# Three 16-row pieces of a projection with high and low rows in one stationary tile

**Profile.** The page is one execution under the profiler, slowest core; times in us unless marked ns, Lnnn a source line. Parts: engine busy times, 40 slices in busy tenths (PEclk is TensorE's granted clock), DMA queues, the critical chain, the costliest instruction groups (busy, mean ns, idle before and its releaser), DMA issues.

```text
span 2385.6 us, 52289 instructions
## 1 busy us (share of the span) xinstructions
PE 2295.3 (96%) x22135; PEld 2173.2 (91%) x22135; DVE 1898.3 (80%) x2189; ACT 1713.9 (72%) x2414; POOL 292.7 (12%) x224
## 2 busy tenths in 40 slices
PE   7999999989995799999999999999999999999997
PEld 5778988979684799999999999999999999999997
DVE  5626666547435899998999989999899998999985
ACT  7324545367432688888888888888888888888885
POOL 3321222234310000000000000000000000000000
PEclk9999999999998899999999999999999999999999
DMA  4112111241335799999999999999999999999993
GB/s 132 36 64 86 47 48 48 80 137 64 136 103 194 253 365 353 377 351 366 368 353 371 359 362 372 351 370 359 357 378 352 370 359 351 382 354 367 362 346 132
DMA packets 337886, 633.06 MB, mean 265 GB/s; under 512 B 12653, under 2 KB 66061, under 8 KB 337525
## 3 DMA queue, kind: packets, MB, share of 16 engines
q1 hardware_dynamic: 330132, 611.99, 72.0%
q0 software_dynamic: 7520, 17.73, 3.8%
HBM read 603.72 MB, written 25.89 MB: 264 GB/s over the span
## 4 chain that ended last, share of the span: by engine, by line
PE 87%; issue 4%; DVE 4%; ACT 2%; DMA 1%; POOL 1%; POOLq 0%; ACTq 0%; DVEq 0%; SPq 0%
PE ps L2069 41%; PE ps L2093 20%; PE ps L697 5%; PE ps L1738 4%; PE ps L790 4%; PE ps L719 4%; PE ps L1352 2%; PE ps L767 2%; PE ps L736 1%; PE ps L2105 1%; PE ps L1336 1%; PE ps L755 1%; PE ps L2044 1%; PE ps L1763 1%; POOL w_lo L596 0%
## 5 line engine op out<-in xcount | busy, mean ns | idle before, releaser
L2227 DVE TENSOR_TENSOR wlo<-raw,whi 128x2048 bf16<-128x2048 f32 (+1 forms) x436 | 963.1, 2222 | 50.6 <-ACT whi L2133 46.6
L2133 ACT ACTIVATE whi<-raw 128x2048 fp32r<-128x2048 f32 (+1 forms) x436 | 804.9, 1859 | 35.1 <-PE ps L2093 35.1
L2069 PE MATMUL ps<-xx,whi 128*128 128x264 f32 x4512 | 594.4, 287 | 4.7 <-DVE xx L2278 4.7
L2069 PEld LDWEIGHTS ps<-xx,whi 128*128 128x128 f32 x4512 | 560.2, 189 | 4.9 <-DVE xx L2278 4.9
L2093 PE MATMUL ps<-hx,whi 128*128 128x264 f32 x2256 | 300.7, 288 | 0.0
L2069 PE MATMUL ps<-xb,wlo 128*128 128x132 bf16 x4512 | 296.8, 220 | 0.0
L2093 PEld LDWEIGHTS ps<-hx,whi 128*128 128x128 f32 x2256 | 281.9, 188 | 0.0
L2069 PEld LDWEIGHTS ps<-xb,wlo 128*128 128x128 bf16 x4512 | 266.4, 97 | 7.2
L2227 DVE TENSOR_TENSOR wlo_last<-raw,whi_last 128x2048 bf16<-128x2048 f32 (+1 forms) x108 | 240.4, 2226 | 11.2 <-ACT whi_last L2133 10.8
L2143 ACT ACTIVATE low<-ps 128x264 f32<-128x264 f32 x352 | 137.9, 392 | 114.3 <-PE ps L2069 104.2
L2133 ACT ACTIVATE whi_last<-raw 128x2048 fp32r<-128x2048 f32 (+1 forms) x108 | 201.3, 1864 | 8.7 <-PE ps L2093 8.7
(11 more groups left out here) (254 smaller groups left out, 3545.8 us busy)
## 6 DMA issues: line engine op xcount, KB each, us to landing
raw<-in_w_gate SPq DMA_DIRECT2D x80, 2048.0 KB, 13.1
raw<-in_w_up SPq DMA_DIRECT2D x80, 2048.0 KB, 10.8
raw<-in_w_down SPq DMA_DIRECT2D x64, 2048.0 KB, 11.0
raw<-in_w_down SPq DMA_DIRECT2D x32, 1536.0 KB, 8.2
raw<-in_w_gate SPq DMA_DIRECT2D x16, 1024.0 KB, 9.3
raw<-in_w_up SPq DMA_DIRECT2D x16, 1024.0 KB, 11.8
vw<-in_w_in SPq DMA_DIRECT2D x28, 256.0 KB, 3.0
w<-in_w_in SPq DMA_DIRECT2D x12, 512.0 KB, 5.4
```

Of the source, the lines that this page charges most:

```text
L2069: mm = pe.matmul(banks(b + i)[:, 0:width], w[:, k, i * P:(i + 1) * P], x[:, k], start=(first and k == 0), stop=(not first and k == KD - 1) ...
L2133: nc.scalar.activation(shaped(whi[n % R_SPLIT], u), unit_raw(raw, ex, u), ACT.Copy).then_inc(hi_ready, 1)
L2227: nc.vector.tensor_tensor(shaped(wlo[n % R_SPLIT], u), unit_raw(raw, ex, u), shaped(whi[n % R_SPLIT], u).bitcast(F32), ALU.subtract).then_ ...
```

**Timings so far.**

| | us |
|---|---|
| time, median of 3 runs (lowest, highest) | 2388.43 (2385.47, 2392.14) |
| the profiled execution: time, span | 2387.42, 2385.6 |
| TensorE matmul busy in the span | 2295.3 (96%) |
| VectorE, ScalarE, GpSimd busy | 1898.3, 1713.9, 292.7 |
| fills (line 719), share of the chain that ended last | 4% |
| window 190 to 230 us (first fills): TensorE busy | 39.18 of 40.00 |
| window 230 to 270 us: TensorE, VectorE, ScalarE, GpSimd busy | 38.99, 28.04, 20.81, 10.19 of 40.00 |

**Reference program.**

```python
m = jnp.broadcast_to(meta.astype(x.dtype)[None], (B, N_META, x.shape[-1]))   # N_META = 16
h = jnp.concatenate([m, x], axis=1)
...
h = _rmsnorm(x, g_mix)
z = h @ w_in                                  # (L, 1024) @ (1024, 3600)
...
mv = z[..., OFF_ML_V:OFF_ML_O]                # columns that the changed pieces compute
mo = z[..., OFF_ML_O:OFF_GATES]
```

**Modification.** A tile `hs` holds, for each depth slice, 48 columns: the 16 high meta rows, 16 zeros, the 16 low meta rows. Three GpSimd operations fill it once. Fills 9, 18 and 27 run two passes over each slice: the high weights by all 48 columns, the low weights by the first 16. The bank then has the high rows' sum in rows 0 to 15 and the low rows' part in rows 32 to 47. In the next step ScalarE copies rows 32 to 47 to `fz` behind its two exponentials (`softmax`), and VectorE adds rows 0 to 15 to them behind its two maxima and ahead of `combine`. Fill 0 has three passes as before.

```diff
@@ -364,6 +364,7 @@
     Vm = low_map("Vm", [P, HALF])
     fz = [low_map(f"fz{i}", [P, 256]) for i in range(3)]
     mixS = low_map("mixS", [P, HEADS, P])
+    hs = low_map("hs", [P, KD, 48], F32R)
 
     conv = Map(nc, base, A_Q, A_V)
     zp = conv("zp", [P, G, T + 2])
@@ -385,6 +386,7 @@
     sq_ready, ss_ready, rstd_ready = sem("sq_ready"), sem("ss_ready"), sem("rstd_ready")
     qn_ready, qkT_done, qkT_read = sem("qn_ready"), sem("qkT_done"), sem("qkT_read")
     lam_exp = sem("lam_exp")
+    meta_copied = sem("meta_copied")
     pad_clear = e["pad_clear"]
     act_step, dve_step, pool_step = (e[k] for k in "act_step dve_step pool_step".split())
 
@@ -623,6 +625,9 @@
             low_h(c)
         for u in range(UB, NW):
             low_w(u)
+        nc.gpsimd.memset(hs[:, :, N_META:2 * N_META].bitcast(F32), 0.0)
+        nc.gpsimd.tensor_copy(hs[:, :, 0:N_META], h_hi[:, :, 0:N_META].bitcast(F32))
+        nc.gpsimd.tensor_copy(hs[:, :, 2 * N_META:48], h_lo[:, :, 0:N_META].bitcast(F32))
         for u in range(NW, N_W):
             low_w(u)
         for v in range(3):
@@ -702,6 +707,19 @@
             if 2 <= i < 2 * NZ + 2:
                 turn_qk(i - 2)
 
+        def meta_fill(hb):
+
+            for k in range(KD):
+                v = UB * hb + k // 2
+                if k % 2 == 0:
+                    pe.wait_ge(v_low, v + 1)
+                wh, wl = v_hi[v % NV][:, k % 2, 0:width(hb)], v_lo[v % NV][:, k % 2, 0:width(hb)]
+                terms = [(48, wh), (N_META, wl)]
+                for m, w in terms if k < KD - 1 else terms[::-1]:
+                    mm = pe.matmul(banks(7, m)[:, 0:width(hb)], hs[:, k, 0:m], w, start=(k == 0 and m == 48),
+                                   stop=(k == KD - 1 and m == 48), skip_group_check=True)
+            mm.then_inc(f_done, 1)
+
         def fill(f):
 
             hb, c = divmod(f, NZ)
@@ -709,6 +727,9 @@
                 pe.wait_ge(qkT_read, N_QK)
             else:
                 pe.wait_ge(f_read, f)
+            if c == 0 and f > 0:
+                meta_fill(hb)
+                return
             at = slice(ZCOL[c], ZCOL[c] + ZROWS[c])
             for k in range(KD):
                 v = UB * hb + k // 2
@@ -942,6 +963,13 @@
                 act.wait_ge(mix_stored, 16 * t)
             src = banks(4)[:, 0:HALF].rearrange("p (h t) -> p h t", h=HEADS)[:, :, 0:R]
             nc.scalar.activation(mixS[:, :, 0:R], src, ACT.Copy).then_inc(oT_read, 1)
+
+        def copy_fill(f):
+
+            act.wait_ge(f_done, f + 1)
+            part = banks(7)[2 * N_META:48, :]
+            act.wait_ge(z_stored[f % 3], 16 * (NZ // 3 + f // 3))
+            nc.scalar.activation(fz[f % 3][0:N_META, :], part[:, 0:256], ACT.Copy).then_inc(meta_copied, 1)
 
         def high_q(h):
             nc.scalar.activation(q_hi[:, h], qT[:, h], ACT.Copy).then_inc(q_high, 1)
@@ -994,6 +1022,8 @@
                 high_q(s + 1)
             if s < N:
                 softmax(s)
+            if s - 1 in FILL and FILL[s - 1] % NZ == 0:
+                copy_fill(FILL[s - 1])
             if 2 <= s <= N + 1:
                 read_turned(s - 2)
             if s - 1 in FILL and FILL[s - 1] % NZ == NZ - 1:
@@ -1137,6 +1167,10 @@
             dve.wait_ge(f_done, f + 1)
             if f >= 3:
                 dve.wait_ge(z_stored[f % 3], 16 * (NZ // 3 + f // 3))
+            if f > 0 and f % NZ == 0:
+                dve.wait_ge(meta_copied, f // NZ)
+                nc.vector.tensor_tensor(fz[f % 3][0:R, :], banks(7, R)[:, 0:256], fz[f % 3][0:R, :], ALU.add).then_inc(f_read, 1)
+                return
             if f < NZ:
                 nc.vector.tensor_copy(gz[0:R, f, :], banks(7, R)[:, 256:256 + 16])
             nc.vector.tensor_copy(fz[f % 3][0:R, :], banks(7, R)[:, 0:256]).then_inc(f_read, 1)
@@ -1173,6 +1207,8 @@
                 low_q(s + 1)
             if s < N:
                 maxima(s)
+            if s - 1 in FILL and FILL[s - 1] % NZ == 0:
+                read_fill(FILL[s - 1])
             if s == 0:
                 for x in diffT:
                     nc.vector.memset(x[:], 0.0).then_inc(pad_clear, 1)
@@ -1181,7 +1217,7 @@
                 sum_out(t)
             if 1 <= s <= N:
                 combine(s - 1)
-            if s in FILL:
+            if s in FILL and FILL[s] % NZ != 0:
                 read_fill(FILL[s])
 
         f, li = gt[:, 1::2, :], gt[:, 0::2, :]
```

**Outcome.** Run time stayed within half a per cent, up by 0.18%.

The kernel after the change took 2391.37 us, median of 19 runs (2390.15 to 2393.93), against 2387.63 us for the kernel before on the same chips. The ratio is 1.0018 with a 95% interval of 1.0012 to 1.0024, that is 2.9 to 5.7 us of 2387.6 us: a small loss, clear of the noise. The two medians differ by 3.74 us. The profiled execution took 2391.06 us, its span is 2389.2 us.

What follows compares the result with a forecast made beforehand. TensorE, close to always busy, was taken as the bound, the end moving only with its start after each meta piece. Delays of 1.2, 0.8 and 1.1 us summed to +3.1 us (0.13%): 2391.4 us, range 2386.5 to 2396.

Steps and rivals of the forecast that it cites:

- The bank comes back late, and that outweighs eight matmuls fewer a piece: Three meta pieces: 24 matmuls become 16, at most 2.8 us saved in all; later bank release makes the sum +3.1 us.
- The next fill starts 1.2, 0.8 and 1.1 us late at the three places: TensorE's fill after each meta piece: waits for exponentials, ScalarE's copy and VectorE's add; first start near 242.5 instead of 241.24.
- the exponentials were to end 0.3 us earlier: ScalarE at the first place: without VectorE's copy ahead of the maxima, both exponentials end near 241.6 instead of 241.91.
- The shorter pieces gain only 0.3 us, since they catch up with GpSimd's weight split: Meta pieces: the last two of eight slices need GpSimd's fourth low part, ending at 237.80; pieces end some 0.3 us earlier.
- At the first and third place the gain falls into a wait for `combine`: After the first and third meta piece: the next transpose waits for VectorE's combine at 239.60 anyway, absorbing the 0.3 us gain.
- The strongest way to slower, VectorE held so long that the next transposes wait as well: ScalarE's copy delays VectorE's combine; three places lose a further 2 us each: 2398 us; chance of over 0.3% slower 0.07.
- The set-up on GpSimd costs nothing: GpSimd's three small added operations fit in a gap of 4.19 us and add nothing.

**Why the prediction was right in the main, and where terms were mis-sized.**

The forecast was a small loss, 3.1 us to 2391.4 us; measured were 2391.37 us and a ratio of 1.0018 (1.0012 to 1.0024). That the two times agree to 0.03 us is luck: the forecast stood on 2388.43 us for the kernel before, of which 19 runs gave 2387.63, and the loss was larger, 3.74 us by the medians and 4.25 us by the traces. (2388.43 and 3.1 make 2391.5, besides, and not 2391.4.)

The cause of the loss: the PSUM bank of the three meta pieces (fills 9, 18 and 27) is given back later, because its reading goes through ScalarE's program, where the copy stands behind two exponentials of the next step. At each of the three places TensorE then waits 1.45 us for VectorE's add, 4.35 us in all. With only the copy put ahead of the exponentials, the kernel took 2386.68 us, ratio 0.9994 (0.9985 to 1.0003): the loss was gone. Against a kernel with the two passes but without the low part's copy and add, the next fills begin 1.72, 1.70 and 1.69 us later, 5.11 us in all; the shorter pieces give back 0.86 us of it, which leaves the 4.25.

- *The bank comes back late, and that outweighs eight matmuls fewer a piece.* Right, by these numbers. Moving VectorE's reading a step later in the old kernel, without ScalarE, measured 1.0002 (0.9993 to 1.0011). So neither the later step nor ScalarE as such costs the time, but the copy's place behind the exponentials.
- *The next fill starts 1.2, 0.8 and 1.1 us late at the three places.* Mis-sized: the traces show 1.70, 0.89 and 1.66 us. At the first place the forecast had the fill at 242.5 and the trace has it at 242.94, allowing for the 0.34 us by which the two traces differ already. The largest part, 0.25 us, comes from a step that failed: with VectorE's copy gone from in front of the maxima, the exponentials were to end 0.3 us earlier. They came only 0.06 us earlier, because the first exponential doesn't wait for the maxima alone. It writes a probability buffer that TensorE must first have transposed out for the unit two steps back, and those transposes wait for `combine`, in which VectorE scales and joins two such buffers. The trace gives the transposes as what released the exponential, after 3.08 us. With VectorE's reading moved in the old kernel the maxima also came earlier, and the exponential again waited for the transposes, 3.09 us. A further 0.09 us is the read of the second exponential's sum, which ends at 242.00 in the trace before, where the forecast took the end of the main record, 241.91. The rest is handoffs: from the end of the exponentials to the next fill there is 1.00 us (242.28 to 243.28), of which the copy and the add are 0.37 and 0.41 us; 0.22 us pass between the engines, for which the forecast had only its rounding from 242.4 to 242.5.
- *The shorter pieces gain only 0.3 us, since they catch up with GpSimd's weight split.* Wrong. From the piece's first matmul to the start of the scores behind it there were 2.96 us and are 2.04: the full 0.92 us, with no wait for GpSimd. The prediction waited for the wrong split. GpSimd splits four weight tiles around the piece, but it runs one tile ahead (`low_v(4)` stands before its loop, which starts at `v = NV`, 5). The fourth of them, which ends at 237.80 in the trace before, belongs to the next block of columns; the last two slices need the third. In the kernel after, the fourth begins at 236.85, behind the third, and the matmuls that need the third begin at 237.26, still in time:

```profile
236.85 1.28 POOL L603 TENSOR_TENSOR vw_lo<-vw,vw_hi 128x512 fp32r<-128x512 f32 x1
...
237.26 0.28 PE L719 MATMUL ps<-vw_hi,hs 128*48 128x256 f32 x1
```

- *At the first and third place the gain falls into a wait for `combine`.* Right: TensorE's idle time before the transposes went from 0.23 to 1.14 us. With the low part left out, so that nothing waits for ScalarE, the time from a piece's first matmul to that of the next fill was 5.79 and 5.80 us at the first and third place, against 5.81 and 5.83 before, and only the second fell, from 5.96 to 5.15 us. So the whole gain to be had here was 0.8 us, 0.03%.
- *The strongest way to slower, VectorE held so long that the next transposes wait as well.* It didn't come: VectorE's idle 1.69 us moved its `combine`, but the transposes that need it, at 247.25 us, show no wait, and neither do those at the other two places (302.82 and 359.01 us).
- *The set-up on GpSimd costs nothing.* Right: three operations in 0.72 us, with 3.45 us of the gap left over.

Why `combine` is the limit at the first and third place: at the first its two large operations took 1.48 and 1.43 us while GpSimd was splitting weights and scaling rows; one step later, with GpSimd idle, 0.50 and 0.77 us. At the second place GpSimd was done before the second operation began, and that took 0.77 us. VectorE's maxima, which read PSUM, took 1.31 us beside a busy GpSimd and 1.32 us beside an idle one. The Trainium skill, page "Trainium Architecture — The Big Picture", section "What this means for kernel authors", says that VectorE and GpSimd share a pair of memory ports and that it is an exclusive lock; the trace agrees so far as the longer times go, and no run here separated the lock from other causes.

**What to carry to other kernels.**

Count a saving on the busiest engine only up to the next wait on that engine: here 0.92 us saved twice moved into a wait that grew from 0.23 to 1.14 us. When the reading of a buffer is moved to another engine, look at what stands ahead of it in that engine's program order, and at what that in turn waits for; a 0.37 us copy behind two exponentials made TensorE wait 1.45 us at each place; ahead of them the loss was gone. Where a row stands for several instructions (x3), find from the program which of them the consumer waits for. To check such a story, measure the time between the same two events in every trace: its sum over the three places gave 0.18%, the measured ratio.

**What the runs showed of the hardware.**

- A matmul with 256 moving columns was spaced 0.116 to 0.117 us from the next, with a stationary tile of 16 columns in every matmul (24 in 2.79 us) or of 48 and 16 by turns (16 in 1.87 us), at a granted clock of 1.00. The load of the tile took 94 ns for 16 columns and 122 ns for 48 and was hidden at either size.
- An exponential that also sums its row shows a second record of 0.18 to 0.20 us, the read of the accumulator. Two exponentials with their reads lasted from 240.81 to 242.28 us, 1.47 us, where the two main records are 0.70 and 0.69 us.
- A copy of 16 rows by 256 columns from PSUM took 0.37 us on ScalarE and 0.41 us on VectorE; an add of the same size 0.41 us.
